# A hybrid diffusion step with an expert layer on one core: the first expert's tokens found by counting, the other choices moved into the first expert, context rows gathered in pieces, box sums on VectorE

**Profile.** The page is one execution under the profiler, slowest core; times in us unless marked ns, Lnnn a source line. Parts: engine busy times, 40 slices in busy tenths (PEclk is TensorE's granted clock), DMA queues, the critical chain, the costliest instruction groups (busy, mean ns, idle before and its releaser), DMA issues.

```text
span 1334.3 us, 20502 instructions
## 1 busy us (share of the span) xinstructions
PE 1215.9 (91%) x8373; PEld 1075.8 (81%) x8373; DVE 440.3 (33%) x909; ACT 306.3 (23%) x667; POOL 204.7 (15%) x229
## 2 busy tenths in 40 slices
PE   5899789998999707999999999999999999999992
PEld 3555445555888606999999999999999999999992
DVE  6455896575237981110110110110110110110123
ACT  4144363624444401111110110110110110110122
POOL 3406252100111101011011011011011011011022
PEclk9799899999999857999999999999999999999996
DMA  9931220234323484798898898898898899898854
GB/s 327 298 107 59 87 76 19 95 95 164 121 96 134 177 272 137 255 299 248 287 299 245 289 293 251 288 287 258 280 287 265 275 285 274 274 281 274 277 168 169
DMA packets 251716, 289.32 MB, mean 217 GB/s; under 512 B 5952, under 2 KB 239600, under 8 KB 251424
## 3 DMA queue, kind: packets, MB, share of 16 engines
q1 hardware_dynamic: 239560, 253.84, 58.9%
q0 software_dynamic: 10592, 30.19, 8.8%
q10 hardware_dynamic: 1528, 4.81, 0.9%
HBM read 265.20 MB, written 23.61 MB: 216 GB/s over the span
## 4 chain that ended last, share of the span: by engine, by line
PE 60%; ACT 1%; POOL 0%; DVE 0%; DMA 0%; issue 0%; POOLq 0%; ACTq 0%; DVEq 0%
PE ps L1487 57%; PE ps L1447 1%; PE ps L1458 1%; PE ps L1449 1%; DMA x_c<-h_rows,gi_ctx 0%; ACT junk L640 0%; POOL rstd L677 0%; POOL out_dram L805 0%; PE ps L1464 0%; ACT xt L618 0%; DVE o_c L1196 0%; DVE o_l L1204 0%; DVE x_l L1245 0%; ACT junk L653 0%; POOL rstd L678 0%
## 5 line engine op out<-in xcount | busy, mean ns | idle before, releaser
L1487 PE MATMUL ps<-xt,raw 128*128 128x144 f32 x3072 | 383.7, 287 | 2.7 <-ACT xt L621 2.7
L1487 PEld LDWEIGHTS ps<-xt,raw 128*128 128x128 f32 x3072 | 380.4, 191 | 2.8 <-issue 2.8
L1487 PE MATMUL ps<-hid,more 128*128 128x144 f32 x2048 | 255.1, 287 | 0.0
L1487 PEld LDWEIGHTS ps<-hid,more 128*128 128x128 f32 x2048 | 251.7, 190 | 0.4
L1348 PE MATMUL ps<-h_t,raw 128*128 128x384 f32 x576 | 197.4, 505 | 19.1 <-ACT r_a L533 17.4
L1348 PEld LDWEIGHTS ps<-h_t,raw 128*128 128x128 f32 x576 | 112.6, 197 | 102.0 <-ACT r_a L533 22.3
L1164 DVE TENSOR_TENSOR hid<-ps,gate_s 128x288 f32<-128x288 f32 x64 | 29.3, 457 | 399.0 <-PE ps L1487 399.0
L1487 PE MATMUL ps<-xt,more 128*128 128x144 f32 x1024 | 128.1, 286 | 0.0
L1487 PEld LDWEIGHTS ps<-xt,more 128*128 128x128 f32 x1024 | 126.5, 190 | 0.0
L604 ACT ACTIVATE gate_s<-ps 128x288 f32<-128x288 f32 x64 | 26.3, 411 | 427.1 <-PE ps L1487 427.1
L761 POOL TENSOR_TENSOR spare<-spare 128x1 f32<-128x1 f32 x34 | 6.5, 193 | 705.7 <-DVE o_l L1204 567.5
(11 more groups left out here) (261 smaller groups left out, 1099.4 us busy)
## 6 DMA issues: line engine op xcount, KB each, us to landing
more<-in_w_exp_down_dram SPq DMA_DIRECT2D x64, 1024.0 KB, 5.0
raw<-in_w_exp_gate_dram SPq DMA_DIRECT2D x48, 1024.0 KB, 7.4
raw<-in_w_exp_up_dram SPq DMA_DIRECT2D x48, 1024.0 KB, 8.5
raw<-in_w_mod_dram SPq DMA_DIRECT2D x24, 1024.0 KB, 11.9
more<-in_w_exp_gate_dram SPq DMA_DIRECT2D x16, 1024.0 KB, 5.7
more<-in_w_exp_up_dram SPq DMA_DIRECT2D x16, 1024.0 KB, 5.0
raw<-in_w_in_dram SPq DMA_DIRECT2D x6, 1024.0 KB, 7.7
y_rows<-x POOLq DMA_DIRECT2D x9, 512.0 KB, 5.1
```

What stands on the lines that cost most here:

```text
L1487: ins = pe.matmul(ps[:, j % BANKS, i * CAP:(i + 1) * CAP], e_unit(j)[:, c, i * P:(i + 1) * P], src[:, c, :], start=(c == 0), stop=(c == KC ...
```

**Starting point.**

- median of 3 runs: 1336.83 us (1335.98 to 1338.18)
- the profiled execution: time, span: 1336.33 us, 1334.3 us
- busy: TensorE, VectorE, ScalarE, GpSimd: 1215.9, 440.3, 306.3, 204.7 us
- mean granted TensorE clock: 0.955
- TensorE on the last chain: 60% of the span
- first expert product: at 513.62 us

**Task.**

```python
hn = rmsnorm(x) * (1 + scale1) + shift1
u_pool, u_lru, u_gate = split(hn @ w_in)              # 512 columns each
y_pool = (box_mean(u_pool, w=2,4,8,16) - u_pool) @ w_pool * pool_scale
xc = conv4(u_lru)                                     # depthwise
y_lru = gelu(u_gate) * (rglru(xc, forward) + rglru(xc, backward))
x = x + gate1 * (concat(y_pool, y_lru) @ w_out)
h = rmsnorm(x) * (1 + scale2) + shift2
aff = softmax(h @ w_router)                           # 16 experts
g, idx = top_k(aff.T, cap)                            # each expert picks cap tokens
out = (silu(h[idx] @ w_gate) * (h[idx] @ w_up)) @ w_down * g
x = x + gate2 * scatter_add(out, idx)
y = rmsnorm(x) * g_final
```

**Modification.** Four edits.

1. **Box sums.** `doubling` moves from GpSimd's program to VectorE's, as `windows(g)` straight ahead of `pooling(g)`; `box_ready` goes. The groups' places in VectorE's order move: 3 between the two scans of block 0, 2 after the first scan of block 1, 1 after the second scan of block 2, 0 after the first scan of block 3.
2. **Expert 0's latents by counting.** A latent is picked by expert 0 if fewer than 128 latents have a larger affinity; that number is its place. TensorE turns expert 0's affinity of each tile, spread over 128 columns, and `first` holds all of them on every partition. VectorE counts, for the tokens of tile t (one per partition), those that beat them: `count_tile(t)` in the tile's turn against tiles up to t, `count_later` in turn 7 and seven compares in turn 8 against later ones. Eight one-hot matrices and a product on TensorE put token number and affinity in order (`i_first`, `g_first`).
3. **The other experts' rounds.** Turns 5 to 7 hold 3 rounds instead of 4. Before expert 0 there are 18 rounds, then only the context rounds. Two follow `gather_index(0)`, and four come ahead of each of the first three `hidden(0, k)`. The tops are turned after product 7 of expert 0, and the gather and turn of expert 1's input follow; `turn_input(1)` stands after product 10.
4. **Context rows in pieces.** The gather fetches 128 pieces of 128 columns (`x_part`, by `i_part`) instead of 16 rows; one transpose turns them. VectorE scales all context columns in two instructions; ScalarE's four and VectorE's four small ones go.

```diff
-            for q, g in enumerate(POOL_ORDER):           # GpSimd
-                if q > 0:
-                    pool.wait_ge(pooled, q)
-                pool.wait_ge(job_read, JOB[("P", g)] + 1)
-                doubling(g, pad_c[:, q % 2, :], box_c, ...)
-                doubling(g, pad_l[:, q % 2, :, :], wide, tall[:, PAD:PAD + GRID_H, :], along_row, GRID_W)
-                doubling(g, tall, high, along_column(high[g % 2], 0, GRID_H), along_column, GRID_H)
-                pool.nop().then_inc(box_ready, 1)
+            def windows(g):                              # VectorE
+                dve.wait_ge(pads_ready, 1)
+                dve.wait_ge(job_read, JOB[("P", g)] + 1)
+                (the same three calls, with dve.tensor_tensor)
             scan(0, 0)
+            windows(3)
+            pooling(3)
             scan(0, 1)
             modulate(5)
             scan(1, 0)
-            pooling(3)
+            windows(2)
+            pooling(2)
             conv(2)
...
+            def count_tile(t):
+                a, b = t * P, t * P + P
+                p = probs[:, t, 0:1]
+                dve.wait_ge(first_kept, t + 1)
+                if t > 0:
+                    link(dve.tensor_scalar(compared[:, 0:a], first[:, 0:a], p, None, ALU.is_ge, ALU.add,
+                                           accum_out=counts[:, t, 0:1]))
+                link(dve.tensor_scalar(compared[:, a:b], first[:, a:b], p, None, ALU.is_gt, ALU.add,
+                                       accum_out=counts[:, t, 1:2]))
+                link(dve.scalar_tensor_tensor(out=compared[:, a:b], in0=first[:, a:b], scalar=p, in1=lower,
+                                              op0=ALU.is_equal, op1=ALU.mult, accum_out=counts[:, t, 2:3]))
+            def count_later(tiles, a, b, c):
+                for t in tiles:
+                    lo = max(a, t * P + P)
+                    link(dve.tensor_scalar(compared[:, lo:b], first[:, lo:b], probs[:, t, 0:1], None, ALU.is_gt,
+                                           ALU.add, accum_out=counts[:, t, c:c + 1]))
+            def route_first():
+                link(dve.tensor_reduce(place, counts, AX.X, ALU.add))
+                link(dve.tensor_tensor(place[:, 0:6], place[:, 0:6], late[:, 0:6], ALU.add))
+                dve.tensor_copy(chosen[:, :, 1], probs[:, 0:8, 0]).then_inc(hot_ready, 1)
+                for t in range(8):
+                    dve.tensor_scalar(one_hot[:, t, :], count_up, place[:, t:t + 1], None, ALU.is_equal)\
+                       .then_inc(hot_ready, 1)
...
-                if s >= TILES_A:
-                    rounds(3 if s == NT - 1 else 2)
-            rounds(2 * ROUNDS)
+                if s == 7:
+                    count_later(range(6), 0, 7 * P, 3)
+                if s == 8:
+                    (seven compares of first[:, 7 * P:8 * P] with tiles 0 to 6)
+                    route_first()
+                if s >= TILES_A and s < NT:
+                    rounds(2 if s == TILES_A else 3 if s == NT - 1 else 1)
+                if s == NT - 1:
+                    keep_first()
+                    rounds(2)
...
             def input_back(e):
                 dve.wait_ge(x_turned, e + 1)
+                c = xt[:, :, CAP_L:CAP]
+                dve.tensor_tensor(c, ps[:, 5, 0:P]..., scale_a[:, :, 1]..., ALU.mult).then_inc(ctx_raised, 1)
                 (four tensor_scalar of the latent columns, as before)
-                (four tensor_scalar of 128x16)
+                dve.wait_ge(ctx_raised, e + 1)
+                ins = dve.tensor_tensor(c, c, mod[:, SHIFT2:SHIFT2 + KC, 1]..., ALU.add)
...
             gather_index(0)
+            dve.tensor_copy(g2_part[:, :], ps[:, 5, 0:P]).then_inc(ctx_routed, 1)
+            rounds(2)
             input_back(0)
-            expert(0, True, False)
+            for k in range(3):
+                rounds(4)
+                hidden(0, k)
+            rounds(2 * ROUNDS)
+            latent_tops()
+            hidden(0, 3)
+            latent_routes()
+            gather_index(1)
+            input_back(1)
...
+                if s == NT:                              # TensorE, ahead of the context tile's logits
+                    for t in range(8):
+                        pe.wait_ge(hot_ready, t + 2)
+                        ins = pe.matmul(ps[:, 7, 2 * P:2 * P + 2], one_hot[:, t, :], chosen[:, t, :],
+                                        start=(t == 0), stop=(t == 7))
+                    ins.then_inc(first_summed, 1)
...
-                for k in range(KC):
-                    ins = pe.transpose(ps[:, 5 - k // 4, k * CAP_C:(k + 1) * CAP_C], x_c[:, k * P:(k + 1) * P],
-                                       ident[0:CAP_C, 0:CAP_C])
+                ins = pe.transpose(ps[:, 5, 0:P], x_part[:, :], ident[:, :])
...
-                    if j == 7 and not is_last:
+                    if j == 7 and not is_last and not is_first:
                         turn_input(e + 1)
+                    if j == 7 and is_first:
+                        turn_tops()
+                    if j == 10 and is_first:
+                        turn_input(1)
```

More of the change, by code:

```diff
@@ L202, in hybrid_step_kernel @@
         aff_c = sb("aff_c", [NE, N_CTX], stack=phase2)
+        aff_wc = [sb(f"aff_wc{i}", [NE, N_CTX], stack=phase2) for i in range(2)]
         aff_w = [sb(f"aff_w{i}", [NE, max(TILES_A * P, N_LAT - TILES_A * P)], stack=phase2) for i in range(2)]
@@ L628, in expert @@
                         silu(e, j // 2)
-                    if j == 8 and not is_last:
+                    starts = isinstance(e, int) and e == 0
+                    if j == 8 and not is_last and not starts:
                         input_front(e + 1)
@@ L1047, in _ @@
             mixer_low(1)
+            dve.tensor_copy(spread[:, :].rearrange("p (k n) -> p k n", n=CAP_C),
+                            ident[0:CAP_C, 0:CAP_C].unsqueeze(1).broadcast_to([CAP_C, KC, CAP_C])).then_inc(parts_ready, 1)
+            dve.tensor_copy(g2_cols[:, :].rearrange("p (k n) -> p k n", n=CAP_C),
+                            mod[:, GATE2:GATE2 + KC, 1].unsqueeze(2).broadcast_to([P, KC, CAP_C])).then_inc(parts_ready, 1)
+            link(dve.tensor_tensor_scan(count_up, ones[:, :], ones[:, :], -1.0, ALU.mult, ALU.add))
@@ new lines, in count_later @@
+            def count_later(tiles, a, b, c):
+                for t in tiles:
+                    lo = max(a, t * P + P)
+                    link(dve.tensor_scalar(compared[:, lo:b], first[:, lo:b], probs[:, t, 0:1], None, ALU.is_gt, ALU.add,
+                                           accum_out=counts[:, t, c:c + 1]))
+            def route_first():
[5 more added lines that the diff above has]
+                       .then_inc(hot_ready, 1)
@@ L1139, in _ @@
-            dve.tensor_copy(g_ctx[:, :], ps[0:CAP_C, 5, 0:NE]).then_inc(routed, 1)
-            dve.tensor_copy(i_ctx[:, :], ps[0:CAP_C, 5, NE:2 * NE]).then_inc(routed, 1)
+                if s == 7:
+                    count_later(range(6), 0, 7 * P, 3)
+                if s == 8:
+                    for t in range(7):
+                        link(dve.tensor_scalar(compared[:, 7 * P:8 * P], first[:, 7 * P:8 * P], probs[:, t, 0:1], None,
+                                               ALU.is_gt, ALU.add, accum_out=counts[:, t, 3:4] if t == 6 else late[:, t:t + 1]))
+                    route_first()
@@ new lines, in _ @@
+                if s >= TILES_A and s < NT:
[3 more added lines that the diff above has]
+                    rounds(2)
+            for n in range(CAP_C // 8):
+                top_round(aff_c[:, :], [w[:, 0:N_CTX] for w in aff_wc], top_c, top_ci, n, CAP_C // 8)
+            link(dve.tensor_copy(top_cf[:, :], top_ci[:, :]))
+            dve.tensor_scalar(top_cf[:, :], top_cf[:, :], float(N_LAT), None, ALU.add).then_inc(ctx_top, 1)
```

198 lines of the change are left out of this document (125 added, 73 removed).

**Effect.** New time over old: 0.9756, so faster.

The changed kernel takes 1303.69 us (median of 4 runs, 1302.62 to 1305.13), the kernel before 1336.40 beside it (1334.31 to 1338.18). The ratio is 0.9756, with a 95% interval of 0.9739 to 0.9774: 2.4% faster. The prediction was 1306 us, range 1299 to 1316. The profiled execution took 1305.13 us, its span is 1303.3.

The account below looks back on a forecast made before the run. Time was seen in three places: the mixer, the search for the experts' tokens, and TensorE's work per expert. 1336.33 - 10.8 - 13.2 - 6.9 + 0.5 = 1305.9, median 1306 us; own range 1301 to 1312, with rivals 1299 to 1316.

Parts of the forecast that it names:

- Box sums: Mixer: sums moved to VectorE return time lost to GpSimd's contention, shortening TensorE's waits before input products; 10.8 us gained.
- the bound of a fifth more: Mixer: if shifted operands cost a fifth more, 23.7 us on the path become 28.5 and the gain is 6.
- Counting: Search before expert 0: 14 of 32 rounds removed, compares and one-hots added; first expert product 13.2 us earlier.
- the slow end: Counting: compares that also sum priced without the fast mode, with 0.10 us for the read.
- C: Counting: compares with a sum dearer than the two-input row, by 0.5 us each on 19; 1316 us, chance 0.10.
- D: Counting: compares with a sum run at the fast row's rate; 1301 us, chance 0.12.
- The first gather: Before expert 0: GpSimd's pause and two gathers take 5.8 us to landing, nothing added for the DMA queue.
- Expert 0: Expert 0 with rounds inside: next gather lands at T + 44.9, needed at T + 46.0; 0.5 us added.
- Per expert: Later experts: eight context transposes (0.60 us) become one of 0.11; 0.49 us in each of 14, 6.9 us gained.
- B: Mixer: box sums cost VectorE what GpSimd's contention did, mixer ends at most 3 us earlier; 1314 us, chance 0.12.
- E: Expert 1's gather lands 3 to 5 us late because the next weights stream at the same time; 1310 us, chance 0.05.
- F: Every expert: 128 small pieces come so late that TensorE waits; landing of 16 us gives 1350 us, chance 0.03.

Follow-up runs that it names:

- holding the weights: Changed kernel with the four down units of expert 0's weights (4 MB) issued only after both of expert 0's gathers landed: 1299.43 us, ratio 0.9723.
- whole rows: Changed kernel with its fourth edit undone: context rows gathered whole, eight transposes of 16 rows, small scalings back; parts' product still ahead of the gather: 1316.06 us, ratio 0.9839.

**Why the prediction was right, and where its terms were off.**

**Box sums: right** (10.8, measured 10.5, and the same in the run with this edit alone). The contention was read rightly from two rows of one operation, 3.87 and 1.36 us. The price of a sum was exact (2.16 us for 1920 elements), the bound of a fifth more was not needed. At the second wait the product fell from 17.44 to 15.75, as forecast. Behind the first wait it still takes 17.44 instead of 15.75, which the step left out: after 3.31 us of idle time the granted clock is 0.65 from 140.54 to 144.00, and 1.00 from 158 to 185. The missing 0.3 us are the "nearly nothing" of the second wait: the forecast let the product begin at 183.8, set by ScalarE, but it began 1.02 us behind the gate products, at 185.93, which is 184.1 in the time of the kernel before (its start-up is 1.8 shorter).

**Counting: right in kind, 2.0 us too dear.** From the first mix product to the last index I had 12.1 us less (12.5, and 0.4 for the extra transposes), it is 14.1. Taking the slow end for a compare with a sum was right: 0.35 us for 128 elements and 1.15 for 896 against the "near 0.3" expected, with 0.08 for the read. Rivals C and D are both out. Of the 2.0 us, 1.3 lie between the context tile's residual and the end of the one-hots (14.4 us for 15.7, spread over its items, the one-hots most), and 0.8 in five rounds and the keep (10.2 us for 11.0).

**The first gather: the step that failed.** "The expert weights had all been issued by 485, so I add nothing for the DMA queues." Issued is not landed: in the changed kernel the DMA engines stayed busy for some 9 us after the last issue, and a gather among them took 6.83 us instead of 3.48. That is a price of 3.3 us, shown by holding the weights (3.46) and by whole rows (6.98). With the turning at 1.4 instead of 1.2 the first expert product came 12.2 us earlier by the frame of the mix product, for 13.2.

**Expert 0: right in kind.** No wait came of the rounds inside it. The second gather was issued at 530.40, T + 37.7 against the T + 38.3 of the forecast, and it landed 5.2 us later, so the turning at 538.50 waited for nothing. From T to the first product of expert 1 it is 50.7 us, in the 50 to 51.5 forecast. The stretch was 0.4 us shorter, I had 0.5 longer. Of the 0.4, 0.3 lie in the first 256 products, which begin at a granted clock of 0.50 and take 33.35 to 34.40 us in the runs here; behind them it is 22.12 us for 22.24, so the smaller transposes (0.69) pay for the turn of the tops (0.55 with the products behind it).

**Per expert: the term that was mis-sized.** 0.49 forecast, 0.69 measured, 14 times: 2.8 us more than the 6.9. I priced the transposes and not the later weight load behind them. The chain had it, as 19.80 us for five products that at 3.92 each make 19.60.

**In sum** the misses are 2.8 us more gain in the fourteen turns, 2.0 for the counting, 0.9 for expert 0, 0.2 for the turning, and 3.3 less for the gather, 0.3 less for the mixer. That makes 2.3 more, and takes the 30.4 us forecast to 32.7, for the 32.8 of the stretches. Rivals B (box sums as dear as the contention), E and F did not occur. That 1306 came within 2.3 us of 1303.7 is partly luck: counted without their signs the misses are 9.5 us.

**What to carry to other kernels.**

Compare one operation of one shape at several times of the trace: a factor of three between two rows of the same form points to a resource that another engine holds, and moving that engine's work can pay even if the receiving engine stands on the path. When a step is made earlier, price the transfers it now meets by when they land, not by when they were issued; the share of the DMA engines by stretch shows it. And when a wait is removed, look what stands on each other engine at the new time, since the next one (here VectorE's rounds) may be waiting a microsecond behind.

**What the runs showed of the hardware.**

- VectorE instructions with two SBUF inputs beside GpSimd's two-input adds each took about 2.0 to 2.1 us longer, whether over 140 or 1792 elements, and sixteen of them went by with sixteen adds in the same 51 us; beside memsets none did.
- An indirect gather of 128 pieces of 512 bytes and one of 16 rows of 4 KB, each issued 1.4 us behind a gather of 128 latent rows ahead of expert 0, take the same: 3.41 to 3.48 us with no weights on their way, 6.44 to 6.98 with weights streaming (6.83 to 6.98 but for one run).
- A change from 16-row to 128-row weights on TensorE costs 0.16 to 0.20 us, wherever in the turning it stands. The next weight load starts 0.07 us before its product's place, where it otherwise has 0.27; that the late load is the cause is read from these rows and not tested by itself.
- The start-up, whose code no kernel here changes, varied by up to 3.4 us between profiled runs, the mixer behind it by 0.3 at most for one code.
